# Hybrid encoder layer on eight cores: the second segment's q in two halves of columns, and the bias table in four transfers of all 128 rows

## The chip, the cores and the metric

The kernel runs on the 8 NeuronCores of one Trainium2 chip. The metric is the device time in microseconds (us) of the slowest core. The cores share no data: each computes 2048 of the 16384 tokens, and reads 128 tokens more on either side.

## The reference

One encoder layer: a pre-norm, one projection, windowed attention beside pooling, gates, an output projection, a post-norm and a residual.

```
h = rmsnorm(x, pre_norm_g)
q, k, v, g_a, u_p, g_p = split(h @ w_in)            # 512, 128, 128, 512, 512, 512 columns
s = q k^T / 8 + rel_bias[t5_bucket(key - query)]    # 8 q heads, 2 kv heads, |key - query| <= 128
p = exp(s - m) / (sum exp(s - m) + exp(sink - m))
a = (p v) * silu(g_a)
y = (centred mean of u_p over 2/4/8/16 tokens - u_p) @ pool_w * pool_scale * silu(g_p)
out = x + rmsnorm([a | y] @ w_out, post_norm_g)
```

Masked keys get -1e30. `x` is 16384 x 1024 in float32, `w_in` 1024 x 2304, `w_out` 1024 x 1024.

## The kernel before

A core holds 18 x tiles of 128 tokens (0 to 17; tiles 0 and 17 are the neighbours') and works through four segments of 512 tokens, 16 query blocks and 64 pairs of block and head couple. Every engine runs one program made from one list of steps, `ORDER_TEXT`. Each engine takes from it the steps that concern it, in that order, and semaphores do the rest. So the place of a word in the list is the place of an instruction in each engine's queue.

The words that matter here. `xq.e`: ScalarE squares x tile e; `xr.e`: GpSimd makes its 1/rms (two small instructions, `sb_r` and `sb_rstd`); `xs.e`: VectorE scales it into `sb_xb`; `xt.e`: TensorE transposes it into PSUM (L542) and VectorE copies it to `sb_hT`. `cast.j`: ScalarE and GpSimd turn half of a 512 KB weight tile each into bf16 (casts 0 and 1 are k and v, 2 to 5 q, 6 to 9 u, then the gates). `k`, `v`, `q`, `u`, `ga`, `gp`: eight matmuls per group of columns (L553, L562, L586), and the copy out of PSUM by ScalarE. `qj` is q of the first segment, taken weight tile by weight tile (L574). `qk.b.c`: scores of block b, head couple c (L615), bias added and maximum found by VectorE (L833), exp by ScalarE (L760). `pt`, `pv`, `on`: transpose of P, times v, normalization. `warm.n`: n small matmuls on the identity that keep TensorE busy (L590). `bias`: GpSimd prepares `mneg` (the key mask) and two sink columns of the bias table B. Each projection group and each transpose takes one of five PSUM banks, in the order of the list.

The SP queue issues nearly all DMAs. Its first ones stand in `FRONT_TEXT`: `slot.i` is load i of the ring of six x tiles (slot.0 to slot.9 are x tiles 0 to 9), `early.j` weight tile j, `bias.i` a piece of the bias table. A load into a slot in use waits for the tile before it there to be consumed.

The bias table: TensorE multiplies a one-hot matrix with `rel_bias`, ScalarE copies the 128 x 257 result to `tab` in SBUF and issues its store to DRAM (`tab_scr`, sixteen copies that are each shifted by one element, semaphore `scr`); then 16 transfers bring it back skewed into B, 16 rows each, eight for the head couples 0 and 1 (`hank0`) and eight for 2 and 3 (`hank1`). VectorE waits for `hank0` ahead of the first pair's scores, and for `hank1` ahead of the third's:

```
                if n in (1, 3):
                    dve.wait_ge(sig[f"hank{n // 2}"], 128)
                if n == 1:
                    dve.wait_ge(sig["pool_bias"], 2)
```

## Time and profile before

| | us |
|---|---|
| three runs, slowest core | 268.14, 269.33, 269.34; median 269.33 |
| the profiled execution, its own time | 270.4 |
| its span on the slowest core (core 1), first to last instruction | 269.3 |
| spans of all eight cores | 264.5 to 269.3 |
| TensorE busy on core 1 | 248.2 (92% of the span) |
| VectorE, ScalarE, GpSimd busy | 181.4, 180.1, 147.0 |

The span is 1.1 us shorter than the execution's own time. Busy time is an average over the whole span. The core's 16 DMA engines are busy from about 7 us on, and TensorE is busy without a break from about 43 us.

### The profile page before, as it was taken

How to read it: one execution, taken by the hardware profiler on the slowest of the kernel's cores; microseconds unless marked ns; L12 is line 12 of the kernel's file. 1: busy time of each engine (PE TensorE's matmuls, PEld its weight loads, DVE VectorE, ACT ScalarE, POOL GpSimd, SP SyncE). 2: the span in 40 equal slices, each digit the busy share in tenths (PEclk: the TensorE clock that was granted, in tenths of full speed). 3: DMA queues.
4: the chain of work that ended last, by engine and by line, in shares of the span. 5: the costliest groups of instructions: out<-in, count | busy, mean ns of one | idle time of the engine just before them, and what ended most of it. 6: DMA issues, size and time to landing. Idle time of an engine off the chain costs nothing.

```text
span 269.3 us, 7597 instructions; the slowest of 8 cores (264.5 to 269.3 us)
## 1 busy us (share of the span) xinstructions
PE 248.2 (92%) x2042; PEld 146.8 (54%) x2042; DVE 181.4 (67%) x455; ACT 180.1 (67%) x462; POOL 147.0 (55%) x201
## 2 busy tenths in 40 slices
...
GB/s 142 301 304 315 275 245 328 314 57 154 253 349 244 229 44 276 120 167 178 234 83 108 100 122 274 227 146 224 216 62 167 39 215 157 64 213 218 237 125 187
DMA packets 55258, 51.94 MB, mean 193 GB/s; under 512 B 40561, under 2 KB 43282, under 8 KB 55218
## 3 DMA queue, kind: packets, MB, share of 16 engines
...
q14 instruction: 22, 0.18, 0.3%
...
## 4 chain that ended last, share of the span: by engine, by line
PE 84%; DMA 5%; SPq 5%; issue 2%; DVE 2%; ACT 1%; POOL 1%; DVEq 0%; ACTq 0%; POOLq 0%
PE ring L586 38%; PE ring L673 20%; PE sS L615 8%; DMA sb_slots<-x_ext 5%; PE ob L638 4%; SPq L430 4%; PE ring L562 3%; PE ring L542 2%; PE ring L553 2%; PE ring L625 2%; PE ring L646 1%; PE ring L656 1%; SPq L439 1%; PE ob L590 1%; DVE sb_xb L792 1%
## 5 line engine op out<-in xcount | busy, mean ns | idle before, releaser
L586 PE MATMUL ring<-sb_hT,sb_Win_b 128*128 128x512 bf16 (+4 forms) x608 | 111.6, 334 | 0.1
L760 ACT ACTIVATE sb_P<-sb_sc,sb_nm 128x385 bf16<-128x385 f32 x128 | 77.9, 610 | 38.3 <-DVE sb_nm L833 29.9
L833 DVE CUSTOM_DVE_ANT_0 sb_sc<-sS,sb_B 128x385 f32<-128x385 f32 x128 | 66.3, 555 | 31.0 <-PE sS L615 19.0
L586 PEld LDWEIGHTS ring<-sb_hT,sb_Win_b 128*128 128x128 bf16 x608 | 53.7, 98 | 45.3 <-issue 1.1
L673 PE MATMUL ring<-sb_Wout_b,sb_G 128*128 128x512 bf16 x256 | 60.5, 379 | 0.1
L673 PEld LDWEIGHTS ring<-sb_Wout_b,sb_G 128*128 128x128 bf16 x256 | 24.1, 98 | 25.2 <-issue 0.4
L1038 POOL TENSOR_TENSOR sb_slots<-sb_os,sb_slots 128x1024 f32<-128x1024 f32 x14 | 33.3, 2391 | 0.0
L615 PE MATMUL sS<-sb_kz,sb_qT 128*128 128x384 bf16 x128 | 32.2, 330 | 0.0
L932 POOL TENSOR_SCALAR sb_r<-sb_ms 128x1 f32<-128x1 f32 x15 | 4.5, 300 | 48.3 <-ACT sb_junk L766 48.2
L766 ACT ACTIVATE sb_junk<-ring 128x512 bf16<-128x512 f32 x32 | 18.9, 589 | 13.0 <-PE ring L673 11.7
L695 ACT ACTIVATE sb_junk<-sb_slots 128x1024 bf16<-128x1024 f32 x18 | 19.0, 1054 | 8.3 <-DMA sb_slots<-x_ext 8.0
L809 DVE SCALAR_TENSOR_TENSOR sb_G<-sb_tt,ring 128x512 bf16<-128x512 f32 x32 | 21.4, 682 | 4.6 <-ACT sb_tt L739 4.6
L760 ACT ACTIVATION_READ_ACCUMULATOR sb_P<-sb_sc,sb_nm 128x1 f32 x128 | 24.0, 187 | 0.0
L998 POOL TENSOR_TENSOR sb_ta<-sb_upT 128x527 f32<-128x527 f32 x16 | 17.5, 1093 | 11.8 <-ACT sb_upT L747 6.0
L896 DVE SCALAR_TENSOR_TENSOR sb_os<-ring,sb_rstd,sb_gpost 128x512 f32<-128x512 f32 x30 | 21.1, 744 | 3.7 <-POOL sb_rstd L934 3.6
L739 ACT ACTIVATE sb_tt<-ring 128x512 f32<-128x512 f32 x32 | 18.5, 582 | 5.4 <-PE ring L586 5.2
L926 POOL TENSOR_SCALAR sb_r<-sb_ms 128x1 f32<-128x1 f32 x18 | 4.4, 245 | 30.8 <-ACT sb_junk L695 30.3
L638 PEld LDWEIGHTS ob<-sb_v,sb_PT 128*128 128x128 bf16 x384 | 17.0, 98 | 6.1
L638 PE MATMUL ob<-sb_v,sb_PT 128*128 128x64 bf16 x384 | 19.0, 193 | 0.0
L862 DVE TENSOR_TENSOR sb_onorm<-ob,sb_rden 128x512 bf16<-128x512 f32 x16 | 11.1, 692 | 11.0 <-PE ob L638 6.2
L792 DVE TENSOR_SCALAR sb_xb<-sb_slots,sb_rstd 128x1024 bf16<-128x1024 f32 x10 | 7.6, 761 | 14.2 <-PE ring L574 8.0
L542 PE MATMUL ring<-sb_ident,sb_xb 128*128 128x128 bf16 x144 | 12.6, 242 | 4.2 <-DVE sb_xb L792 3.0
...
## 6 DMA issues: line engine op xcount, KB each, us to landing
...
sb_B<-tab_scr SPq DMA_DIRECT2D x16, 68.0 KB, 8.3
sb_os<-w_in SPq DMA_DIRECT2D x2, 512.0 KB, 13.0
```

The lines of the kernel that those rows point to most:

```text
L586: m = pe.matmul(bank(tok)[:, off:off + m_], lhsT=Win_b[:, dk, wcol:wcol + 128], rhs=hT[:, dk, col:col + m_], start=(dk == 0), stop=(dk == 7))
L615: m = pe.matmul(sS[:, g, 1 - g:385 - g], lhsT=qT[s % 2][:, c, (b % 4) * 128:(b % 4 + 1) * 128], rhs=kz[:, g, b * 128:b * 128 + 384], start ...
L638: m = pe.matmul(ob[:, h * 64:(h + 1) * 64], lhsT=PT[:, (n - 1) % NPT, 3 * g + j, :], rhs=v[:, (b + j) % RING_V, 64 * g:64 * g + 64], start ...
L673: m = pe.matmul(bank(tok), lhsT=lhs, rhs=Wout_b[:, ek, half * 512:(half + 1) * 512], start=(ek == 4), stop=(ek == 3))
L695: act.activation(out=junk[:], in_=slot(("xs", e)), func=AF.Square, scale=1.0 / 32.0, accum_out=ms[:, e:e + 1]).then_inc(sig["act_sq"], 1)
L739: act.activation(out=tt[:, (n - 1) % 2, :], in_=bank(tok), func=AF.Tanh, scale=0.5).then_inc(sig["act_tanh"], 1)
L760: act.activation(out=P[:, (n - 1) % 3, 31 + 385 * g:416 + 385 * g], in_=sc[:, g, :], func=AF.Exp, bias=nm[:, g:g + 1], scale=-1.0, accum_o ...
L766: act.activation(out=junk[:, 0:512], in_=bank(tok), func=AF.Square, scale=1.0 / 32.0, accum_out=ms2[:, t, half:half + 1]).then_inc(sig["ac ...
L809: dve.scalar_tensor_tensor(out=G[s % 2][:, c + (4 if which == "gp" else 0), :], in0=tt[:, (n - 1) % 2, :], scalar=1.0, in1=bank(tok[1:]), ...
L833: dve.tensor_tensor_reduce(out=sc[:, g, :], in0=sS[:, g, 0:385], in1=Bf[:, bias0(c, g):bias0(c, g) + 385][:, ::-1], scale=-1.0, scalar=3e3 ...
L896: dve.scalar_tensor_tensor(out=os_[:, t % 2, cols], in0=bank(("oh", t, half)), scalar=rstd2[:, t:t + 1], in1=gpost[:, cols], op0=ALU.mult, ...
L1038: pool.tensor_tensor(out=slot(tok), in0=os_[:, t % 2, :], in1=slot(tok), op=ALU.add).then_inc(sig["pool_res"], 1)
```

## The change

q of the second segment (`q.1.c`, 512 columns, x tiles 5 to 8) is split into `qa.1.c` (the 256 columns of tiles 5 and 6) and `q.1.c` (those of tiles 7 and 8). Each half is a group of eight matmuls in a bank of its own, with a copy of its own. `qa.1.0` stands ahead of x tile 8's transpose, and `qa.1.1` to `qa.1.3` behind the first pair's scores.

The bias table is stored with copies of 8 x 400 elements instead of 8 x 512, with its margins of -1e30 (a second small store of 16 x 112), and comes back in four transfers of all 128 rows x 800 elements (the last 784): in all 4 x 400 KB where it was 16 x 68 KB. They stand behind x tile 9 and the first weights of u. VectorE no longer fills B with -1e30; it copies the sink columns itself, two small copies ahead of the first and of the third pair's scores. The list of steps is written anew up to the first pair of block 3; from `qk.3.1` on it is the same.

```diff
-TAB_COPY = 8 * 512 + 128
+TAB_COPY = 8 * 400 + 128
@@ ORDER_TEXT
-warm.8.0 xr.0 xq.0 xq.1 xs.0 xs.1 xs.2 xt.0 xt.1 xs.3 xq.2 xq.3 warm.8.1 xt.2 xt.3 xs.4 xr.1 xr.2 warm.8.2 xq.4 xr.3 cast.0 warm.8.3 xr.4 cast.1
+xs.0 bias xs.1 warm.8.0 warm.8.1 xt.0 xt.1 xs.2 xr.0 xr.1 xq.0 xr.2 xt.2 xq.1 xq.2 xr.3 xr.4 warm.8.2 xq.3 xq.4 warm.8.3 cast.0 cast.1 cast.2 xs.3
...
-qk.0.0 q.1.0 xs.9
+qk.0.0 q.1.0 xs.9 qa.1.1 qa.1.2 qa.1.3
@@ FRONT_TEXT
-slot.0 slot.1 slot.2 slot.3 slot.4 early.0 early.1 early.2 early.3 early.4 early.5 slot.5 slot.6 slot.7 slot.8 bias.0 bias.1 bias.2 bias.3 slot.9 bias.4 bias.5 bias.6 bias.7
-    early.6 bias.8 bias.9 bias.10 bias.11 bias.12 bias.13 early.7 bias.14 bias.15 early.8 poolw.0 early.9
+slot.0 slot.1 slot.2 slot.3 slot.4 early.0 early.1 early.2 early.3 early.4 early.5 slot.5 slot.6 slot.7 slot.8 slot.9 early.6 bias.0 bias.1 bias.2
+    early.7 early.8 bias.3 early.9 poolw.0
@@ load_bias
-            k, rows = i // 8, i % 8 * 16
-            c0 = 112 - rows
-            sp.dma_start(out=B[rows:rows + 16, 4 * k:4 * k + 4, c0:c0 + 272],
-                         in_=bass.AP(tab_scr.tensor, k * 2048 + 128, [[TAB_COPY, 16], [512, 4], [1, 272]])).then_inc(sig[f"hank{k}"], 16)
+            w = 784 if i == 3 else 800
+            sp.dma_start(out=Bf[:, 800 * i:800 * i + w],
+                         in_=bass.AP(tab_scr.tensor, 16 + 800 * i, [[16, 8], [TAB_COPY, 16], [1, w]])).then_inc(sig[f"hank{i // 2}"], 16)
@@ pe_program
+                n_cols = 512
+                if kind == "q" and s == 1:
+                    c0, n_cols = c0 + 256, 256
...
+            elif kind == "qa":
+                s, c = tok[1], tok[2]
+                wait_w_in("q")
+                pe.wait_ge(sig["dve_hT"], 4 * s + 3)
+                wait_bank(tok)
+                for off, col, m_ in ht_pieces((4 * s + 1) * 128, 256):
+                    for dk in range(8):
+                        m = pe.matmul(bank(tok)[:, off:off + m_], lhsT=Win_b[:, dk, c * 128:(c + 1) * 128], rhs=hT[:, dk, col:col + m_], start=(dk == 0), stop=(dk == 7))
@@ act_program
-                    act.dma_start(out=bass.AP(tab_scr.tensor, 128, [[TAB_COPY - 1, 16], [512, 8], [1, 288]]), in_=tab[:, 112:400]).then_inc(sig["scr"], 16)
+                    act.dma_start(out=bass.AP(tab_scr.tensor, 128, [[TAB_COPY - 1, 16], [400, 8], [1, 400]]), in_=tab[:, 112:512]).then_inc(sig["scr"], 16)
+                    act.dma_start(out=bass.AP(tab_scr.tensor, 16, [[TAB_COPY - 1, 16], [1, 112]]), in_=tab[0:16, 0:112]).then_inc(sig["scr"], 16)
@@ dve_program
-        dve.memset(B[:], NEG).then_inc(sig["dve_b"], 1)
...
-                    dve.wait_ge(sig[f"hank{n // 2}"], 128)
-                if n == 1:
-                    dve.wait_ge(sig["pool_bias"], 2)
+                    k = n // 2
+                    dve.wait_ge(sig[f"hank{k}"], 32)
+                    if k == 0:
+                        dve.wait_ge(sig["ld_sink"], 32)
+                    dve.tensor_copy(out=B[:, 4 * k:4 * k + 2, 384], in_=sinkb[:, 2 * k:2 * k + 2]).then_inc(sig["dve_sink"], 1)
+                    dve.tensor_copy(out=B[:, 4 * k + 1:4 * k + 3, 399], in_=sinkb[:, 4 + 2 * k:6 + 2 * k]).then_inc(sig["dve_sink"], 1)
```

Three places show how the instructions move. The first is GpSimd's queue at its start, before the change; behind its memsets (`sb_upT`, the margins of the table) stand the 1/rms of the first x tiles (L926 and L928), and `mneg` (L949) only behind the first weights of q.

```order
L911 MEMSET sb_upT 128x15
L912 MEMSET sb_upT 128x16
L926 TENSOR_SCALAR sb_r<-sb_ms 128x1
L928 TENSOR_TENSOR sb_rstd<-sb_r,sb_nhalf 128x1
...
L922 TENSOR_SCALAR sb_Win_b<-sb_Wout_b,sb_gpre 128x512
L949 TENSOR_SCALAR sb_mneg<-sb_tb 128x256
L951 COPY sb_B<-sb_sinkb 128x2x2
```

The same place with the change.

```order
L932 MEMSET sb_upT 128x127
L933 MEMSET sb_upT 128x128
L970 TENSOR_SCALAR sb_mneg<-sb_tb 128x256
L947 TENSOR_SCALAR sb_r<-sb_ms 128x1
L949 TENSOR_TENSOR sb_rstd<-sb_r,sb_nhalf 128x1
```

`mneg`, which waits for the transfers of the sink logits and of the key mask (`ld_sink`), now stands ahead of the first 1/rms.

The second is TensorE's queue between the first segment's q and the second pair's scores, before the change: L590 is the warm-up, L542 a transpose of an x tile, L553 k of tiles 4 and 5, L562 v of them, L615 and L618 scores and mask, L586 q of the second segment.

```order
L590 MATMUL ob<-sb_ident 128x128 x8
L542 MATMUL ring<-sb_ident,sb_xb 128x128 x8
L590 MATMUL ob<-sb_ident 128x128 x32
L542 MATMUL ring<-sb_ident,sb_xb 128x128 x8
L553 MATMUL ring<-sb_hT,sb_Win_b 128x256 x8
L542 MATMUL ring<-sb_ident,sb_xb 128x128 x16
L562 MATMUL ring<-sb_Win_b,sb_hT 128x128 x16
...
L586 MATMUL ring<-sb_hT,sb_Win_b 128x512 x8
```

The same stretch with the change; L596 is `qa`, L587 the second half, L540 the transposes, L600 the warm-up.

```order
L600 MATMUL ob<-sb_ident 128x128 x40
L540 MATMUL ring<-sb_ident,sb_xb 128x128 x24
L551 MATMUL ring<-sb_hT,sb_Win_b 128x256 x8
L596 MATMUL ring<-sb_hT,sb_Win_b 128x256 x8
L540 MATMUL ring<-sb_ident,sb_xb 128x128 x8
L560 MATMUL ring<-sb_Win_b,sb_hT 128x128 x16
...
L587 MATMUL ring<-sb_hT,sb_Win_b 128x256 x8
L596 MATMUL ring<-sb_hT,sb_Win_b 128x256 x24
```

All 40 warm-up matmuls now stand ahead of tile 5's transpose, k and the first `qa` fill the place ahead of tile 8's, and four half groups (1.0 to 1.3) stand between the first and the second pair's scores where one whole group stood.

The third is the SP queue behind x tile 4 and the weights of k, v and q: before the change, and with it.

```order
L439 DMA sb_slots<-x_ext 128x1024 x4
L453 DMA sb_B<-tab_scr 16x4x272 x4
L439 DMA sb_slots<-x_ext 128x1024
L453 DMA sb_B<-tab_scr 16x4x272 x4
L430 DMA sb_G<-w_in 128x2x512
L453 DMA sb_B<-tab_scr 16x4x272 x6
L430 DMA sb_G<-w_in 128x2x512
```

```order
L439 DMA sb_slots<-x_ext 128x1024 x5
L430 DMA sb_G<-w_in 128x2x512
L452 DMA sb_B<-tab_scr 128x1x800 x3
L430 DMA sb_G<-w_in 128x2x512 x2
L452 DMA sb_B<-tab_scr 128x1x784
L430 DMA sb_G<-w_in 128x2x512
L484 DMA sb_ta<-pool_w 128x4x128
```

X tile 9 and the first weights of u no longer stand behind pieces of the table; the pool weights moved behind the last weights of u.

## Rows read from the trace of the kernel before

**Rows 1.** Spans and mean granted TensorE clock of three cores.

```profile
core 0: 266.2 us, clock 0.997
core 1: 269.3 us, clock 0.989
...
core 4: 268.0 us, clock 0.999
```

**Rows 2.** Chain that ended last, core 1: start us, us, what.

```profile
13.74 14.21 DMA sb_slots<-x_ext
...
38.12 1.01 PE ring L542 x8
```

**Rows 3.** Windows of core 1: busy us (instructions) by engine, PEclk, DMA share, GB/s.

```profile
31.00:38.00 7.00, 4.48 (x64) 3.87 (x64) 3.35 (x6) 4.87 (x11) 2.37 (x6) 1.00 1.07 246
38.00:41.50 3.50, 3.38 (x29) 3.07 (x30) 1.83 (x4) 1.31 (x3) 1.35 (x3) 0.51 1.06 260
41.50:53.40 11.90, 11.90 (x89) 6.67 (x88) 6.18 (x20) 10.17 (x25) 5.05 (x14) 1.00 1.02 327
```

**Rows 4.** TensorE's timeline, core 1: start us, us, engine, line, operation, [idle before].

```profile
19.15 2.09 PE L553 MATMUL ring<-sb_hT,sb_Win_b 128*128 128x512 bf16 x8 [0.37 <-ACT sb_Win_b L710]
...
31.97 1.95 PE L590 MATMUL ob<-sb_ident 128*128 128x128 bf16 x32
...
34.52 1.04 PE L553 MATMUL ring<-sb_hT,sb_Win_b 128*128 128x256 bf16 x8
...
41.48 1.89 PE L586 MATMUL ring<-sb_hT,sb_Win_b 128*128 128x512 bf16 x8
43.21 0.33 PE L615 MATMUL sS<-sb_kz,sb_qT 128*128 128x384 bf16 x1
...
53.38 1.89 PE L586 MATMUL ring<-sb_hT,sb_Win_b 128*128 128x512 bf16 x8
```

**Rows 5.** Waits of TensorE, core 1: us in total, times, longest.

```profile
PE ring L542 <- DVE sb_xb L792: 3.0, 4, 1.3
```

**Rows 6.** TensorE's timeline, core 0.

```profile
37.46 0.61 PE L542 MATMUL ring<-sb_ident,sb_xb 128*128 128x128 bf16 x8 [1.58 <-DVE sb_xb L792]
...
39.25 1.89 PE L586 MATMUL ring<-sb_hT,sb_Win_b 128*128 128x512 bf16 x8
```

**Rows 7.** TensorE's timeline, core 4.

```profile
36.66 0.61 PE L542 MATMUL ring<-sb_ident,sb_xb 128*128 128x128 bf16 x8 [1.12 <-DVE sb_xb L792]
...
50.59 1.89 PE L586 MATMUL ring<-sb_hT,sb_Win_b 128*128 128x512 bf16 x8
```

**Rows 8.** GpSimd's timeline, core 1.

```profile
9.37 0.22 POOL L926 TENSOR_SCALAR sb_r<-sb_ms 128x1 f32<-128x1 f32 x1 [6.65 <-ACT sb_junk L695]
9.74 0.57 POOL L928 TENSOR_TENSOR sb_rstd<-sb_r,sb_nhalf 128x1 f32<-128x1 f32 x1
...
22.04 0.40 POOL L949 TENSOR_SCALAR sb_mneg<-sb_tb 128x256 bf16<-128x256 f32 x1
```

**Rows 9.** ScalarE's timeline, core 1.

```profile
3.46 0.59 ACTq L685 DMA_DIRECT2D sb_tb<-kmask_ends  x1
...
42.10 0.62 ACT L760 ACTIVATE sb_P<-sb_sc,sb_nm 128x385 bf16<-128x385 f32 x1 [0.79 <-DVE sb_nm L833]
...
49.95 1.17 ACT L716 CAST sb_kz<-ring 64x512 bf16<-64x512 f32 x2
...
51.63 0.71 ACT L710 ACTIVATE sb_Win_b<-sb_G,sb_gpre 128x512 bf16<-128x512 f32 x1
```

**Rows 10.** DMA issues, core 1: KB each, median us from issue to landing.

```profile
sb_B<-tab_scr SPq DMA_DIRECT2D x16, 68.0 KB, 8.3
...
sb_upT<-onehot ACTq DMA_DIRECT2D x1, 64.0 KB, 8.2
...
sb_tb<-rel_bias_x ACTq DMA_DIRECT2D x1, 16.0 KB, 6.2
```

**Rows 11.** The SP queue's timeline, core 1.

```profile
36.30 2.19 SPq L430 DMA_DIRECT2D sb_G<-w_in  x1
```

More of the change, by code:

```diff
@@ L67 @@
 ORDER_TEXT = """
-warm.8.0 xr.0 xq.0 xq.1 xs.0 xs.1 xs.2 xt.0 xt.1 xs.3 xq.2 xq.3 warm.8.1 xt.2 xt.3 xs.4 xr.1 xr.2 warm.8.2 xq.4 xr.3 cast.0 warm.8.3 xr.4 cast.1
-    cast.2 k.0 xt.4 bias cast.3 cast.4 v.0 qj.0 cast.5 xs.5 xq.5 qj.1 qj.2 xr.5 qj.3 xr.6 xr.7 warm.8.4 xt.5 warm.8.5 warm.12.6 q.0.0 xs.6 xs.7 q.0.1
-    xq.6 xq.7 xr.8 xq.8 warm.12.7 q.0.2 q.0.3 xs.8 xt.6 k.1 xt.7 xt.8 xq.9 v.1
-qk.0.0 q.1.0 xs.9
-qk.0.1 xt.9 xr.9 pt.0.0 q.1.1 cast.6 cast.7
-qk.0.2 cast.8 k.2 pv.0.0 q.1.2 cast.9
-qk.0.3 q.1.3
@@ L83 @@
-qk.3.0 gp.0.2 wout.3 wout.4 post.0.2 dt.3.0 pp.0.1 dt.3.1 pv.2.0 pt.2.2 pt.2.3 pv.2.1
+xs.0 bias xs.1 warm.8.0 warm.8.1 xt.0 xt.1 xs.2 xr.0 xr.1 xq.0 xr.2 xt.2 xq.1 xq.2 xr.3 xr.4 warm.8.2 xq.3 xq.4 warm.8.3 cast.0 cast.1 cast.2 xs.3
+    cast.3 xs.4 xt.3 xt.4 k.0 cast.4 cast.5 xq.5 qj.0 qj.1 xr.5 v.0 qj.2 qj.3 xq.6 xr.6 warm.8.4 warm.8.5 q.0.0 xs.5 xs.6 xs.7 xq.7 xr.7 q.0.1 q.0.2
+    warm.12.6 warm.12.7 xt.5 xq.8 xt.6 xt.7 xs.8 k.1 qa.1.0 q.0.3 xr.8 xt.8 xq.9 v.1 xr.9 cast.6
+qk.0.0 q.1.0 xs.9 qa.1.1 qa.1.2 qa.1.3
@@ new lines @@
+qk.0.1 cast.7 cast.8 pt.0.0 xt.9 q.1.1 q.1.2
+qk.0.2 k.2 cast.9 pv.0.0
+qk.0.3 q.1.3 pt.0.1 pt.0.2
+qk.1.0 u.0.0 edge uh wa.0.0.0 cast.10 cast.11
+qk.1.1 cast.12 cast.13 u.0.1 pv.0.1 pv.0.2
+qk.1.2 pt.0.3 u.0.2 pv.0.3 yt.0.0 pt.1.0 wa.0.1.0 wa.0.1.1 cast.14 pt.1.1
+qk.1.3 u.0.3 on.0 ga.0.0 yt.0.1
+qk.2.0 gate.ga.0.0 gate.ga.0.1 ga.0.1 wa.0.2.0 wa.0.2.1 wa.0.2.2 cast.15 cast.16 cast.17
+qk.2.1 yt.0.2 pt.1.2 ga.0.2 ga.0.3 pt.1.3 pt.2.0 wout.0 wa.0.3.0 wa.0.3.1 wa.0.3.2 wa.0.3.3
+qk.2.2 gate.ga.0.2 gate.ga.0.3 gate.gp.0.0 gate.gp.0.1 pt.2.1 gp.0.0 gp.0.1
@@ L84 @@
+qk.2.3 post.0.0 pv.1.0 pv.1.1 yt.0.3 v.2 pv.1.2 pv.1.3 uc.1 on.1 wout.1 wout.2 u.1.0
+qk.3.0 gp.0.2 post.0.1 wout.3 wout.4 post.0.2 dt.3.0 pp.0.0 pp.0.1 dt.3.1 pv.2.0 pt.2.2 pt.2.3 pv.2.1
 qk.3.1 wa.1.0.0 wa.1.1.0 wa.1.1.1 yt.1.0 u.1.1 gp.0.3 gate.gp.0.2 gate.gp.0.3 ot.0 pv.2.2 on.2 u.1.2 pv.2.3
@@ L173, in bank_freed @@
     n = NTH[tok]
-    return {"k": ("act_k", 2 * n), "v": ("act_v", n), "q": ("act_q", n), "u": ("act_u", n), "uh": ("dve_uh", n),
+    return {"k": ("act_k", 2 * n), "v": ("act_v", n), "q": ("act_q", n), "qa": ("act_q", n), "u": ("act_u", n), "uh": ("dve_uh", n),
             "ga": ("dve_gate", n), "gp": ("dve_gate", n), "post": ("dve_post", n),
```

47 lines of the change are left out of this document (22 added, 25 removed).

## Prediction

> **What bounds the kernel now.** I read the spans of the cores first, because the slowest one is the time: core 1 with 269.3 us, core 4 with 268.0, core 0 with 266.2 [rows 1]. Then the chain that ended last. From about 43 us on it is TensorE nearly alone. Ahead of that it hangs on the loads of the x tiles: a transfer issued at 13.74 us lands 14.21 us later, and the last of these tiles, x tile 8, is transposed at 38.12 after 1/rms and scaling [rows 2]. So the time is (when TensorE gets its full supply) plus (a fixed amount of matmuls). I measure the first part at one mark: the start of the first u group (`u.0.0`), at 53.38 us on core 1 [rows 4]. It stands behind all of the second segment's q and the first block's scores, so the work ahead of it is the same before and after. Behind the mark core 1 needs 269.3 - 53.4 = 215.9 us, core 4, whose mark is at 50.59 [rows 7], 268.0 - 50.6 = 217.4. From `qk.3.1` on the list is the same, and I take these remainders as fixed.
>
> Core 1 loses two things ahead of the mark. TensorE waits 3.0 us in four gaps for scaled x tiles [rows 5], and is busy only 4.48 of the 7 us from 31 to 38 [rows 3]. Then its granted clock is 0.51 from 38 to 41.5, the lower level of 1.2 GHz, and 1.00 behind it [rows 3]. Tile 8's transpose to the first q group takes 41.48 - 38.12 = 3.36 us there [rows 2, 4], on core 0, with no such drop, 39.25 - 37.46 = 1.79 [rows 6]: the half clock costs 1.6 us.
>
> **The split of q.** A group of eight matmuls of 512 columns takes 1.89 us, one of 256 columns 1.04 [rows 4]; these last to the end of the final matmul, which overlaps the next start. At most 4 x (2.08 - 1.89) = 0.8 us is added. The group of 512 begins at 41.48 and what follows at 43.21, 1.73 later, so 0.16 of the 1.89 is overlap. With the same overlap each half costs 0.88, and the sum is 4 x (2 x 0.88 - 1.73) = 0.1 us. I take 0.2. In return about 0.9 us of matmuls (`qa.1.0`) and k of tiles 4 and 5 stand in the wait for tile 8. The other three `qa` change nothing in the sum of work, but give TensorE 3 x 0.9 us more to do between the first pair's scores and the second's, about 3.5 us with `q.1.0`, where it had 1.7 with the whole `q.1.0`: the bias table may come later by that much.
>
> **The start of the front.** This is the part that I expect to cost. `mneg` is now GpSimd's first step and waits for `ld_sink`. The mask transfer is issued at 3.46 us [rows 9]; its landing stands in no row. The nearest, small ones of the same queue, take 6.2 and 8.2 us [rows 10], so it lands at 9.7 to 11.7. Behind it come 0.40 us of `mneg`, then the first 1/rms, which began at 9.37 [rows 8]. It is late by 9.7 + 0.4 - 9.4 = 0.7 us to 2.7 us. Queued behind it on GpSimd is every other 1/rms, 9.74 + 0.57 - 9.37 = 0.94 us each; VectorE waits for them with the scaling and TensorE with the transposes. GpSimd catches up (four in a row end at 12.1 + 3.8 = 15.9), but the chain of scaling, transposing and copying through two buffers does not, and x tile 4's transpose now also stands ahead of k. I take the queue's slower row: the first k group starts 2.0 us later than its 19.15 [rows 4], at 21.2; the lower end gives 19.9. TensorE has no other work there, as all matmuls need k's or q's tiles. The loads are hardly touched: a ring slot is freed later, but the queue is full then.
>
> **The sum to the mark.** From 19.15 to 53.38 are 34.2 us on core 1. Take off 2.7 of waits (3.0 less one gap of 0.3 ahead of k), 1.6 of half clock, and 0.4 for x tile 4's transpose, now ahead of k; add 0.2 for the split: 29.7 us of work. The list is nearly gapless now: 40 warm-up matmuls (32 took 1.95 us [rows 4]) and k fill. I leave 0.5 us for tiles 7 and 8, which still need scaling in two buffers. The mark is at 21.2 + 29.7 + 0.5 = 51.4 on core 1, 2.0 us earlier. The other bound is tile 8: from 38.12 the rest was 53.38 - 38.12 - 1.6 = 13.7, now less the `qa.1.0` done and with the split 13.0, so 51.1 at best. With the start bound, a core whose loads were early gains nothing from them. On core 4 the mark was at 50.59; with the same start it goes to 51.4, 0.8 us later, and its span to 217.4 + 51.4 = 268.8. Core 1: 215.9 + 51.4 = 267.3. Core 0: 266.4. The slowest core is then core 4 with 268.8, where it was core 1 with 269.3: 0.5 us less. That is against the profiled execution, whose own time of 270.4 is 1.1 above its span and as much above the median of 269.33. From the median, 269.33 - 0.5 = 268.8 us.
>
> **The bias table.** 4 x 400 KB = 1.64 MB replace 16 x 68 KB = 1.11 MB. At 246 GB/s, the rate while the pieces were under way, and 327, the rate without most of them [rows 3], the old ones cost 3.4 to 4.5 us of the queue and the new ones 5.0 to 6.7. The last u weights, issued at 36.30 [rows 11], are cast at 51.63 + 0.71 = 52.3 [rows 9] and the mark was 1.0 behind. In the forecast the larger pieces run at the better rate and cost 1 us more, made up by the pool weights that moved behind. The removed fill of B lay in VectorE's idle start: nothing. The four small copies of sinks, about 0.2 us each by GpSimd's small ones, hide under TensorE's 3.5 us of q. The fewer issues on SP save nothing, since its queue was full.
>
> **Rivals.** (1) The late start is absorbed, because the mask lands early or TensorE's warm-ups only shrink. Then tile 8 bounds: core 4's rest behind it, 50.59 - 36.66 = 13.9 [rows 7], loses 0.7, and its span goes to 267.3; core 1 gains 2.3 and stands at 267.0. The slowest is 2.0 us lower than 269.3: 267.3. For it speaks that the transfers of x tile 5 and on set the pace at 28 us anyway; against it that TensorE had hardly a gap from k to the end of q.
> (2) The table is late: slower. The four transfers read eight blocks of sixteen rows. If the outermost eight spreads them over eight DMA engines instead of sixteen, their 1.64 MB go at 123 to 164 GB/s: 10 to 13 us on these engines, 5.5 to 9 more than before, and both halves of the table and u's last weights wait behind. From the table's second half ScalarE needs exp (1.2 us for a pair [rows 9]), k's copy (1.17) and the last cast (0.71) ahead of the mark, with waits about 4.2 us. It decides from a landing at 51.4 - 4.2 = 47.2 on; two us later gives a mark of 53.4, 2.0 above the forecast: 270.8.
> The Trainium skill has such a rule, in "DMA: Bandwidth & Descriptors", on why a DMA increments its semaphore by 16: a transfer issued so runs on the largest number of engines up to 16 that divides the outermost dimension of both sides. By that rule it is eight here (8 and 128) and rival 2's figures hold; no row here shows such a transfer. It is one reason that this rival has no small chance.
> (3) The clock comes up later, since TensorE has less to do ahead of 20 us: up to 3.4 us of k at 1.2 GHz, 1.7 us more: 270.5.
> (4) The new list only moves the gaps, and another core falls to the half clock: no change, 269.3.
>
> **Numbers.** Forecast 268.8: 0.38 (by itself 268.0 to 269.8). Rival 1: 0.28. Rival 2: 0.18. Rival 3: 0.07. Rival 4: 0.09. About 0.5%, 1.3 us, is what a measurement can tell from no change. Faster by more than that: rival 1 and a little of the forecast, 0.32. Slower: rivals 2 and 3 and a trace of 4, 0.26. Within: 0.42. The range goes from 0.4 below rival 1 to rival 2's price: 266.9 to 270.8.
>
> **What would show it.** In the profile after: GpSimd's first `sb_r` at about 12 us; k's first group at about 21 (not 19.9 or earlier: rival 1); no second stretch of half clock near 38 to 41; `u.0.0` near 51.4 on all cores; core 4 or its like slowest. A wait of VectorE's first or third pair for DMA, or of TensorE for ScalarE between 43 and 53 us, is rival 2. The forecast is wrong if the remainders behind the mark are not 215 to 217.5.

## The result, and the profile after

The changed kernel is slower: 279.12 us median of four runs (278.51 to 279.76) against 268.74 of the kernel before on the same chip (267.62 to 269.34), a ratio of 1.038, with an interval from 1.034 to 1.042. The prediction said 268.8 and at most 270.8. Its profiled execution took 279.76 us, 1.3 more than its span.

The spans of the cores, after, which answer to [rows 1]; no core is left below 273.

```profile
core 0: 277.2 us, clock 0.987
...
core 2: 273.2 us, clock 0.996
...
core 4: 277.4 us, clock 0.993
...
core 6: 278.5 us, clock 0.986
```

The head of the page after, with the chain that ended last by engine and by line.

```profile
span 278.5 us, 7612 instructions; the slowest of 8 cores (273.2 to 278.5 us)
...
PE 57%; DMA 25%; issue 5%; SPq 4%; ACT 3%; DVE 3%; POOL 1%; ACTq 1%; DVEq 0%; POOLq 0%
PE ring L587 24%; PE ring L683 16%; DMA sb_B<-tab_scr 8%; DMA sb_PT<-sb_P 7%; PE sS L625 6%; DMA sb_slots<-x_ext 3%; DMA y<-sb_slots 3%; PE ob L648 3%; DMA tab_scr<-sb_upT 3%; PE ring L635 2%; ACT sb_P L778 2%; SPq L430 2%; PE ring L560 1%;
```

Where the chain was TensorE nearly alone behind the front, two kinds of transfers now stand in it: the bias table with 8% and the DMA transposes of P with 7%. The first was a rival of the prediction. The second stands in none of its parts.

TensorE's timeline of core 6 after, the answer to [rows 4].

```profile
22.07 1.67 PE L551 MATMUL ring<-sb_hT,sb_Win_b 128*128 128x512 bf16 x7 [0.51 <-issue]
...
37.70 1.04 PE L596 MATMUL ring<-sb_hT,sb_Win_b 128*128 128x256 bf16 x8
38.69 0.61 PE L540 MATMUL ring<-sb_ident,sb_xb 128*128 128x128 bf16 x8
...
44.75 0.32 PE L625 MATMUL sS<-sb_kz,sb_qT 128*128 128x384 bf16 x1 [0.63 <-DVE sb_nm L854]
...
54.27 0.32 PE L625 MATMUL sS<-sb_kz,sb_qT 128*128 128x384 bf16 x1 [2.99 <-DVE sb_nm L854]
...
57.86 2.54 PE L587 MATMUL ring<-sb_hT,sb_Win_b 128*128 128x512 bf16 x8
```

VectorE's timeline of the same core: what it waited for ahead of the first and of the third pair.

```profile
43.16 0.17 DVE L847 COPY sb_B<-sb_sinkb 128x2 f32<-128x2 f32 x1 [3.07 <-DMA sb_B<-tab_scr]
...
53.04 0.17 DVE L847 COPY sb_B<-sb_sinkb 128x2 f32<-128x2 f32 x1 [5.03 <-DMA sb_B<-tab_scr]
```

GpSimd's timeline of the same core, the answer to [rows 8].

```profile
11.34 0.41 POOL L970 TENSOR_SCALAR sb_mneg<-sb_tb 128x256 bf16<-128x256 f32 x1 [8.43 <-DMA sb_tb<-kmask_ends]
11.83 0.22 POOL L947 TENSOR_SCALAR sb_r<-sb_ms 128x1 f32<-128x1 f32 x1
```

The DMA issues of the page after, the answer to [rows 10]; the last column, where there is one, is the median from issue to landing.

```profile
sb_G<-w_in SPq DMA_DIRECT2D x4, 512.0 KB, 19.9
...
sb_B<-tab_scr SPq DMA_DIRECT2D x3, 400.0 KB
```

Read in order: the first 1/rms began at 11.83, as forecast (about 12), and k's first group at 22.07 where 21.2 stood. The half group of q (L596) lies ahead of tile 8's transpose without a gap. But VectorE waited 3.07 us for the table's first half and 5.03 for the second, TensorE 0.63 and 2.99 for VectorE, and the mark came at 57.86, not at 51.4. Behind the mark core 6 took 278.5 - 57.9 = 220.6 us. So two of the prediction's quantities failed on this core: the mark by 6.5 us, and the remainder, which it had called fixed at 215 to 217.5, by 3.1 to 5.6.

### The profile page after: what moved, and what is told of

It reads as the page before. It is cut to its first block, busy times and chain, and to the rows that moved or that the text cites. A ratio compares the mean times of both kernels' runs of the same rounds, so it can differ in the third digit from the quotient of the medians.

```text
span 278.5 us, 7612 instructions; the slowest of 8 cores (273.2 to 278.5 us)
## 1 busy us (share of the span) xinstructions
PE 248.9 (89%) x2046; PEld 149.2 (54%) x2074; DVE 180.6 (65%) x458; ACT 179.0 (64%) x466; POOL 148.2 (53%) x199
## 4 chain that ended last, share of the span: by engine, by line
PE 57%; DMA 25%; issue 5%; SPq 4%; ACT 3%; DVE 3%; POOL 1%; ACTq 1%; DVEq 0%; POOLq 0%
PE ring L587 24%; PE ring L683 16%; DMA sb_B<-tab_scr 8%; DMA sb_PT<-sb_P 7%; PE sS L625 6%; DMA sb_slots<-x_ext 3%; DMA y<-sb_slots 3%; PE ob L648 3%; DMA tab_scr<-sb_upT 3%; PE ring L635 2%; ACT sb_P L778 2%; SPq L430 2%; PE ring L560 1%; SPq L452 1%; PE ring L551 1%
## 5 line engine op out<-in xcount | busy, mean ns | idle before, releaser
L587 PE MATMUL ring<-sb_hT,sb_Win_b 128*128 128x512 bf16 (+5 forms) x596 | 106.8, 329 | 2.0 <-DVE sb_G L826 0.9
L854 DVE CUSTOM_DVE_ANT_0 sb_sc<-sS,sb_B 128x385 f32<-128x385 f32 x128 | 67.0, 555 | 27.1 <-PE sS L625 16.6
L587 PEld LDWEIGHTS ring<-sb_hT,sb_Win_b 128*128 128x128 bf16 x608 | 53.9, 98 | 45.5 <-issue 4.1
L683 PE MATMUL ring<-sb_Wout_b,sb_G 128*128 128x512 bf16 x244 | 58.4, 379 | 0.9 <-issue 0.3
L826 DVE SCALAR_TENSOR_TENSOR sb_G<-sb_tt,ring 128x512 bf16<-128x512 f32 x32 | 21.4, 682 | 6.3 <-ACT sb_tt L757 6.3
L757 ACT ACTIVATE sb_tt<-ring 128x512 f32<-128x512 f32 x32 | 18.6, 583 | 5.1 <-PE ring L587 4.3
L648 PEld LDWEIGHTS ob<-sb_v,sb_PT 128*128 128x128 bf16 x384 | 16.7, 98 | 6.4 <-issue 0.6
L809 DVE TENSOR_SCALAR sb_xb<-sb_slots,sb_rstd 128x1024 bf16<-128x1024 f32 x10 | 7.7, 777 | 18.6 <-POOL sb_rstd L949 16.1
L648 PE MATMUL ob<-sb_v,sb_PT 128*128 128x64 bf16 x384 | 18.6, 193 | 0.5 <-DVE sb_onorm L883 0.4
L625 PEld LDWEIGHTS sS<-sb_kz,sb_qT 128*128 128x128 bf16 x128 | 11.0, 99 | 11.6 <-issue 5.2
## 6 DMA issues: line engine op xcount, KB each, us to landing
sb_slots<-w_in SPq DMA_DIRECT2D x8, 512.0 KB, 12.1
```

The costliest lines, as they stand in the source:

```text
L587: m = pe.matmul(bank(tok)[:, off:off + m_], lhsT=Win_b[:, dk, wcol:wcol + 128], rhs=hT[:, dk, col:col + m_], start=(dk == 0), stop=(dk == 7))
L625: m = pe.matmul(sS[:, g, 1 - g:385 - g], lhsT=qT[s % 2][:, c, (b % 4) * 128:(b % 4 + 1) * 128], rhs=kz[:, g, b * 128:b * 128 + 384], start ...
L648: m = pe.matmul(ob[:, h * 64:(h + 1) * 64], lhsT=PT[:, (n - 1) % NPT, 3 * g + j, :], rhs=v[:, (b + j) % RING_V, 64 * g:64 * g + 64], start ...
L683: m = pe.matmul(bank(tok), lhsT=lhs, rhs=Wout_b[:, ek, half * 512:(half + 1) * 512], start=(ek == 4), stop=(ek == 3))
L757: act.activation(out=tt[:, (n - 1) % 2, :], in_=bank(tok), func=AF.Tanh, scale=0.5).then_inc(sig["act_tanh"], 1)
L826: dve.scalar_tensor_tensor(out=G[s % 2][:, c + (4 if which == "gp" else 0), :], in0=tt[:, (n - 1) % 2, :], scalar=1.0, in1=bank(tok[1:]), ...
```

## One ledger for all runs

Every kernel below is read in the prediction's own quantities, each the mean over the eight cores of its profiled execution: the start of k's first group and of the first u group (the mark) on TensorE's timeline, what is left from the mark to the end of the span, and of that the time of block 6, from VectorE's 49th to its 57th scores instruction of 128 (there are eight in a block). The ratio is that of timed runs to runs of before on the same chip.

| kernel | ratio [interval] | k | mark | block 6 | behind the mark |
|---|---|---|---|---|---|
| before | 1 | 18.7 | 51.3 | 15.0 | 215.4 |
| after | 1.038 [1.034, 1.042] | 23.5 | 57.4 | 16.7 | 219.1 |
| e1 after, table on sixteen | 1.027 [1.021, 1.032] | 23.5 | 54.3 | 17.6 | 219.4 |
| e2 e1, mask later | 1.025 [1.019, 1.031] | 21.3 | 53.6 | 17.1 | 218.7 |
| e3 before, new table | 1.020 [1.014, 1.026] | 18.6 | 57.9 | 14.7 | 215.5 |
| e4 after, old table | 1.030 [1.024, 1.036] | 23.2 | 53.4 | 18.5 | 220.5 |
| e5 before, 66 instructions more | 1.006 [1.002, 1.010] | 18.3 | 51.4 | 15.3 | 216.4 |
| e6 e1, whole q | 1.016 [1.008, 1.024] | 23.2 | 54.6 | 14.9 | 215.6 |
| e7 e1, 190 instructions more | 1.016 [1.008, 1.023] | 23.3 | 54.4 | 14.7 | 216.4 |
| e8 before, new table on sixteen | 1.011 [1.004, 1.018] | 18.9 | 53.9 | 14.8 | 216.1 |
| e9 before, 96 instructions more | 1.006 [1.002, 1.009] | 18.5 | 51.3 | 15.3 | 216.8 |
| e10 before, mask first | 1.005 [1.002, 1.009] | 21.7 | 53.0 | 15.0 | 215.6 |
| e11 new list alone, mask later | 1.008 [1.005, 1.012] | 21.4 | 53.1 | 15.2 | 216.0 |
| e12 before, one q group halved | 1.007 [1.004, 1.010] | 18.7 | 53.8 | 14.8 | 215.7 |
| e13 e12, copy ahead | 0.997 [0.993, 1.000] | 18.9 | 51.5 | 15.1 | 215.7 |
| e14 after, 190 instructions more | 1.027 [1.022, 1.032] | 23.7 | 59.3 | 14.8 | 216.2 |
| e15 before, 256 instructions more | 0.999 [0.996, 1.002] | 19.3 | 51.8 | 15.0 | 216.0 |
| e16 e11, warm-ups behind | 1.008 [1.005, 1.011] | 21.5 | 52.5 | 15.4 | 216.6 |
| e17 e13, 236 instructions more | 1.004 [1.002, 1.007] | 19.0 | 52.0 | 14.9 | 216.3 |
| e18 e13 again | 1.001 [0.998, 1.003] | 18.9 | 51.5 | 15.1 | 215.6 |

## Experiments: the table, the list, the halves

**e1: sixteen in the outermost dimension.** The same elements, written so that sixteen divides the outermost dimension of both sides.

```diff
-in_=bass.AP(tab_scr.tensor, 16 + 800 * i, [[16, 8], [TAB_COPY, 16], [1, w]])
+in_=bass.AP(tab_scr.tensor, 16 + 800 * i, [[8, 16], [TAB_COPY, 8], [1, w]])
```

> The changed kernel with one edit: the four table transfers read 16 blocks of 8 rows instead of 8 blocks of 16 rows (same bytes, same packets, same places). Theory A, the table's transfers run on eight of the sixteen DMA engines and hold up everything behind them: both halves of the table land by about 42 and 47 us instead of 43 and 53, the last weights of u by 49 instead of 54, the first u group starts near 52 instead of 58, and the time falls from 279 to 269 to 271. Theory B, the larger size of the transfers (1.6 MB for 1.1) or the new list of steps is the cause: the time stays above 276.

In this and the next expectations theory A is the eight engines, and theory B the size or the list. The ratio fell from 1.038 to 1.027, and the mark from 57.4 to 54.3. The direction is theory A's, but the time stayed at 276.9 us, above theory B's 276, where A had 269 to 271: the eight engines are a part of the loss and not the whole. VectorE's timeline of core 6 in e1: its waits for the table are 0.27 and 0.68 where they were 3.07 and 5.03.

```profile
41.24 0.17 DVE L847 COPY sb_B<-sb_sinkb 128x2 f32<-128x2 f32 x1 [0.27 <-DMA sb_B<-tab_scr]
...
48.14 0.17 DVE L847 COPY sb_B<-sb_sinkb 128x2 f32<-128x2 f32 x1 [0.68 <-DMA sb_B<-tab_scr]
```

The windows of core 6 from 40 to 55 us, after and then e1: busy us of TensorE, its weight loads, VectorE, ScalarE and GpSimd, granted clock, DMA share, GB/s.

```profile
40.00:55.00 15.00, 10.48 (x96) 7.61 (x95) 5.52 (x20) 7.86 (x23) 3.61 (x7) 1.00 0.90 229
```

```profile
40.00:55.00 15.00, 14.64 (x155) 11.29 (x154) 9.82 (x31) 13.67 (x37) 5.73 (x15) 1.00 1.04 303
```

All transfers together moved 229 GB/s with eight in the outermost dimension and 303 with sixteen, and TensorE was busy 10.48 and 14.64 us of 15. No view names the engine of a packet, but the table's 3200-byte packets can be counted: in e3 below (before's list, eight) never more than 8 were under way at once on core 0, in e8 (the same with sixteen) up to 11; in after mostly 8 and at most 11 on core 6, in e1 up to 19. The rule that the prediction names beside rival 2, from the Trainium skill ("DMA: Bandwidth & Descriptors", why a DMA increments its semaphore by 16), agrees with that.

**e2: the mask later.** e1 with `bias` moved from GpSimd's head behind `cast.2`.

> As the one before (16 blocks), and GpSimd's mask step moved from the head of its queue to behind the first weights of q, as before the change. If the late start of the front costs what the prediction said (k's first group 2 us late), this is 0.5 to 1.5 us faster than the kernel with 16 blocks alone; k's first group starts near 19 to 20 us instead of 22. If the x tiles behind bound the mark anyway, no difference beyond 0.3 us.

k's first group came 2.2 us earlier, the mark 0.7, and the ratio moved by 0.002, less than the intervals tell apart. So the late start is mostly absorbed in the new list.

**e3: only the new table.** Before's list and whole q, with the table in its new form, eight outermost.

```diff
 (before's ORDER_TEXT, four transfers of eight blocks at the pieces' places)
+slot.8 bias.0 slot.9 bias.1 early.6 bias.2 early.7 bias.3 early.8 poolw.0 early.9
```

> The kernel before with its own list of steps and whole q, but the new table: four transfers of 128 rows (8 blocks of 16 rows), one where each group of pieces stood. Theory A: slower than before by 4 to 10 us, 273 to 279, with the halves of the table landing past 43 and 48 us. Theory B (the new list is the cause): within 1.5 us of before.

1.020, so the new table alone, in the old list, costs half as much as the whole change. The mark goes to 57.9, and behind it nothing changes (215.5).

**e4: only the list and the halves.** After's list and half groups, with before's sixteen pieces of sixteen rows.

> The changed list of steps and the halves of q, with the table of before: 16 transfers of 16 rows in the new places (twelve behind the first weights of u, four ahead of the last). Theory A: 267.5 to 270, that is the prediction's sum without the table. Theory B, if the list is the cause: 276 or more; if the size is, as theory A.

1.030, although the table was there in time. The mark is 53.4, 2.1 above before's, and then comes what none of the theories had: 220.5 us behind the mark, 5 more than before, 3.5 of them in block 6, far behind `qk.3.1`, from where on the lists are the same. e3 has none of this. So it comes with the list or the halves, not with the table.

## Experiments: block 6

In block 6 ScalarE's exp waits for DMA transposes of P, issued on SP's queue, since it writes P into the buffer that they read. A core makes 48 of these transposes. In the first six traces (before to e4) 38 of the 48 can be compared with themselves: in 37 of the 38 the median time from issue to landing is longer where one 16 KB packet of the queue "q8 instruction" fell between the two, by 0.9 us in the middle. A transfer that takes long also catches a packet more easily, so this alone shows no cause. There are 18 such packets (0.29 MB) in a run. That made a new **theory A**: the packets fetch TensorE's instructions, the halves add some 64 instructions ahead, so the later fetches come earlier, and in block 6 they fall into the transposes. **Theory B**: the list leaves another state of loads and casts behind.

**e5: more instructions in before.** 33 tiny matmuls at TensorE's head, where it is idle until about 10 us. e9 is the same with 48, e15 with 128, e7 and e14 with 95, e17 with 118.

```diff
+        pe.wait_ge(sig["pool_ident"], 3)
+        for _ in range(33):
+            pe.matmul(ob[0:32, 0:32], lhsT=ident[:, 0:32], rhs=ident[:, 0:32], start=True, stop=True)
         pe.wait_ge(sig["ld_e"], 32)
```

> The kernel before with 33 tiny matmuls (32 columns) more at the head of TensorE's program, where it idles until about 10 us; nothing else changes. Theory A: block 6 (VectorE's first scores of it to its first scores of block 7) takes 17 to 19 us instead of 14.7 with the new list because 16 KB instruction fetches now fall into the DMA transposes of P there, which land 1.5 us later each; the fetches sit at fixed counts of TensorE's instructions, and the halves of q add about 64 of these. By A these 66 instructions alone raise block 6 from 14.7 to 17 or more on most cores, the start is unchanged, and the time goes to 271 to 273. Theory B (block 6 is slower because of what the new list leaves over: another state of x loads, casts and weights): nothing changes, 14.7 in block 6, time as before within 0.5%.

1.006, where B had no change beyond 0.5%. But only core 0 had block 6 at 18.6; two cores had 15.1 and 15.5, five 14.7 to 14.8. That is A's direction, but 0.4 us on the mean of block 6 where A had 2 or more on most cores.

**e6: whole q in the new list.** e1 without the words `qa`, with q's groups whole where the second halves stood.

> The new list with the table on sixteen engines, and q of the second segment whole again (the four first halves are gone, the whole groups stand where the second halves stood). Theory A (instruction fetches): some 64 instructions of TensorE fewer, so block 6 is back at 14.7 to 15.5 from 16.7 to 18.9, and the time is 2 to 3.5 us under the new list with halves (276.9), about 274. Theory B (the list's leftovers): block 6 stays at 16.7 or more, and the time is within 1 us of 276.9. Up to the mark q as a whole gives about 0.5 to 1 us back or takes it in both.

Block 6 is back at 14.9 and 215.6 are left behind the mark; the ratio falls from 1.027 to 1.016. So the list by itself does not lengthen block 6.

**e7: the halves kept, more instructions.** e1 with 95 tiny matmuls, all done long before 10 us, as TensorE's timeline of core 0 shows.

```profile
2.59 2.70 PE L516 MATMUL ob<-sb_ident 128*32 128x32 bf16 x95 [2.59 <-POOL sb_ident L932]
9.48 2.04 PE L518 MATMUL ring<-sb_upT,sb_tb 32*128 32x512 f32 x2 [4.20 <-DMA sb_upT<-onehot]
```

> The new list with halves and the table on sixteen engines, with 95 tiny matmuls (190 instructions) more at the head of TensorE's program. With the 64 or so of the halves that makes 256, one fetch of 16 KB more, so that the later fetches stand where they stood before the change. Theory A: block 6 back at 14.7 to 15.5, time 2 to 3.5 us under 276.9, unless the tiny matmuls last beyond 10 us and delay the start by some tenths. Theory B: block 6 at 16.7 or more, 276.9 or a little above.

Nothing is taken away, 190 instructions are added in idle time, and the kernel gets faster, from 1.027 to 1.016. The two intervals just touch (1.021 to 1.032, 1.008 to 1.023), but the traces leave no doubt: block 6 falls from 17.6 to 14.7 on the mean of the cores, what is behind the mark from 219.4 to 216.4, and the start and the mark stay. By chance core 0 of both runs issues the same transfers between 130 and 137 us at the same times to 0.04. SP's timeline, e1 and then e7:

```profile
130.58 2.67 SPq L491 DMA_TRANSPOSE sb_PT<-sb_P  x2
133.35 0.52 SPq L459 DMA_DIRECT2D y<-sb_slots  x1
```

```profile
130.62 2.65 SPq L491 DMA_TRANSPOSE sb_PT<-sb_P  x2
133.37 0.52 SPq L459 DMA_DIRECT2D y<-sb_slots  x1
```

The DMA of that window by queue, and the issues with their median time to landing, e1 and then e7:

```profile
q1 hardware_dynamic: 1802, 0.94, 104.7%
q14 instruction: 2, 0.02, 2.7%
q8 instruction: 1, 0.02, 1.0%
...
sb_slots<-x_ext SPq DMA_DIRECT2D x1, 512.0 KB, 4.3
y<-sb_slots SPq DMA_DIRECT2D x1, 512.0 KB, 6.4
sb_PT<-sb_P SPq DMA_TRANSPOSE x3, 6.5
```

```profile
q1 hardware_dynamic: 1967, 1.14, 96.8%
q14 instruction: 2, 0.02, 1.0%
...
sb_slots<-x_ext SPq DMA_DIRECT2D x1, 512.0 KB, 4.2
y<-sb_slots SPq DMA_DIRECT2D x1, 512.0 KB, 5.2
sb_PT<-sb_P SPq DMA_TRANSPOSE x3, 5.3
```

With the one q8 packet in the window the transposes take 6.5 us in the median, without it 5.3, and the store 6.4 against 5.2. Singly the three transposes take 7.2, 6.5 and 6.4 us with it and 5.1, 5.3 and 6.7 without, so the third gained nothing. The packet itself takes 1.0% of sixteen engines' 7 us, that is 1.1 us of one engine: about what the transfers lose. That would fit a transfer whose last part waits for this one engine, which no view shows. The two small fetches of q14 are in both windows, but take 2.7% of the engines' time with the q8 packet and 1.0% without it. The next scores of a block show the end of it; VectorE's timeline, e1 and then e7, the first scores of block 6 and of block 7:

```profile
128.79 0.55 DVE L854 CUSTOM_DVE_ANT_0 sb_sc<-sS,sb_B 128x385 f32<-128x385 f32 x1
...
147.26 0.56 DVE L854 CUSTOM_DVE_ANT_0 sb_sc<-sS,sb_B 128x385 f32<-128x385 f32 x1 [1.72 <-PE sS L625]
```

```profile
129.08 0.55 DVE L857 CUSTOM_DVE_ANT_0 sb_sc<-sS,sb_B 128x385 f32<-128x385 f32 x1
...
144.34 0.56 DVE L857 CUSTOM_DVE_ANT_0 sb_sc<-sS,sb_B 128x385 f32<-128x385 f32 x1 [0.85 <-PE sS L628]
```

18.5 and 15.3 us. ScalarE's waits of core 0 from 128 to 150 us (us in total, times, longest), e1 and then e7:

```profile
ACT sb_P L778 <- DMA sb_PT<-sb_P: 7.2, 2, 4.7
```

```profile
ACT sb_P L781 <- DMA sb_PT<-sb_P: 4.8, 2, 2.6
```

That the delays of several transposes add up, each being issued late behind the one before, is how I read the 3.2 us on the block; it was not measured step by step.

All 160 core traces of the twenty kernels in the ledger can be sorted by this. Take the first two transposes of block 6, from the issue of the first to the landing of the second. In 30 traces a q8 packet began within 4 us of that issue: block 6 took 15.1 to 19.6, 17.2 in the median. In 22 it began later, in 14 of them with less than 1 us left to the landing: 14.7 to 19.4, median 14.9. In 108 there was none: 14.7 to 16.3, median 14.7. So every block 6 above 16.3 us had the packet in this place, but a packet there does not always cost, and up to 1.6 us come without it.

**e9 and e15: how many.** e9 puts 96 instructions ahead.

> The kernel before with 48 tiny matmuls (96 instructions) at the head of TensorE's program, where 33 left the fetches 8 to 9 us ahead of block 6 on seven cores (block 6 at 14.7 to 15.5) and 10.6 us ahead on core 0 (block 6 at 18.6). Theory A (fetches inside the transposes): with 15 more the fetches stand 10 to 11 us ahead of block 6 and 4 to 5 us behind its start on all cores, as in the new list with halves, and block 6 takes 16.7 or more on most cores; spans 268.5 to 272, time 271 to 273. Theory C (the 18.6 of core 0 was chance, and the new list needs something else for it): block 6 stays at 14.7 on most cores and the time is within 0.7% of before.

1.006. All eight cores had block 6 at 15.1 to 15.9, none at 16.7, and blocks 7 and 8 together 0.4 to 0.9 above before's 27.8. Theory A's forecast of 16.7 and more failed here: the fetch fell about 1.7 us behind the start of block 6, before its first transpose was issued. So the price depends on where in the block the fetch falls. e15 puts 256 ahead.

> The kernel before with 128 tiny matmuls (256 instructions, as many as one fetch of 16 KB brings if an instruction has 64 bytes) at the head. It is the control for the runs with 33 and 48. Theory A: the fetches stand again where they stood, 5 to 6 us ahead of block 6 and 8 to 9 us behind its start, block 6 at 14.7 on most cores, the time as before within 0.3%. Rival: tiny matmuls cost by themselves, whatever their number: 0.6% or more above before.

0.999: with 256 more the time is as before. Tiny matmuls do not cost by their number, and the pattern repeats with 256 instructions: the q8 packets are 18 in before, e5 and e9, and 19 in e7, e14, e15 and e17. From the pages of before and of e15 (packets, MB, share):

```profile
q8 instruction: 18, 0.29, 0.4%
```

```profile
q8 instruction: 19, 0.31, 0.6%
```

The Trainium skill ("Runtime: NRT & Kernel Launch", instruction fetch mechanics) has blocks of 16 KiB with 256 instructions, fetched ahead over a DMA queue, and calls the cost of crossing one mostly hidden. Size and period agree with the traces. The cost agrees only for TensorE, which is busy 5.00 of the 5 us from 133 to 138 around the fetch on core 0 of e1. For the transposes it is not hidden, as e7 and e14 show, and there the measurement decides.

**e14: the changed kernel itself, with 190 more.**

> The changed kernel itself with 95 tiny matmuls (190 instructions) at the head of TensorE's program. Theory A: the later instruction fetches come where they came before the change, block 6 falls from 15.8 to 17.5 us to 14.7 to 15.3, and the ratio to before from 1.038 to 1.027 to 1.033. Theory B (with the table on eight engines something else holds block 6): the ratio stays at 1.036 to 1.040.

1.027 from 1.038, block 6 at 14.8, 216.2 behind the mark. So a good quarter of the loss (0.011 of 0.038) was this. Its mark, 59.3, is later than after's; that the ratio fell all the same speaks for A. Block 6 gives 2.0 us back. A second such place is block 9: 14.6 us in after, 13.7 in before and 13.9 in e14. What falls together there was not looked at.

## Experiments: the start and the half group

**e10: mask first, alone.** Before with `bias` at the head of the list.

> The kernel before with one word moved: the key mask and the sink columns stand at the head of GpSimd's queue. By the prediction's step on the start the first 1/rms is late by 1 to 4 us (it was at 9.4 us) and so is the first group of k, whose start moves from 17.4 to 19.2 to 20 to 22; tile 8 is bound by its load, so little of that reaches the mark: 0 to 1 us, the time within 0.5% of before. If the late start passes on whole, the mark and the time are 1.5 to 3 us later.

k's first group is 3.0 us late (21.7 for 18.7), and the mark 1.7 against that of e9 on the same chip: 1.005. The expectation had 0 to 1: more of it passed on.

**e11: the list alone, with the mask later.** Whole q, old table pieces.

> The new list alone: whole q, the table in the old sixteen pieces at the new places, the mask behind the casts of v and q. Block 6 at 14.7 to 15.5 by theory A. If the late start was the new list's only cost in front, the mark is within 1 us of before's (49 to 53 us) and the time 269 to 270. If the order of x tiles 5 to 8 behind 40 warm-ups costs by itself (the transpose of tile 5 at 33 to 35 us where it was at 31.2), the mark is 1.5 to 3 us later and the time 270.5 to 272.

1.008, the mark at 53.1, 1.8 above e9's. VectorE's timelines from 33 us on, e9 and then e11, core 0: in e11 tile 8 is scaled at 38.27 where it was at 36.37, since three copies of transposes stand ahead of it, and these waited for the 40 warm-ups.

```profile
36.37 0.75 DVE L795 TENSOR_SCALAR sb_xb<-sb_slots,sb_rstd 128x1024 bf16<-128x1024 f32 x1 [1.27 <-POOL sb_rstd L931]
37.04 1.88 DVE L802 COPY sb_hT<-ring 128x1024 bf16<-128x1024 bf16 x3
```

```profile
36.47 1.88 DVE L813 COPY sb_hT<-ring 128x1024 bf16<-128x1024 bf16 x3
38.27 0.74 DVE L806 TENSOR_SCALAR sb_xb<-sb_slots,sb_rstd 128x1024 bf16<-128x1024 f32 x1
```

**e16: 24 of the 40 warm-ups behind tile 5's transpose, tile 8's scaling ahead of tile 7's copy.**

```diff
-warm.12.6 warm.12.7 xt.5 xq.8 xt.6 xt.7 xs.8 k.1
+xt.5 warm.12.6 warm.12.7 xq.8 xt.6 xs.8 xt.7 k.1
```

> The new list alone, as run before (whole q, old table pieces, mask behind the casts), with 24 of the 40 warm-up matmuls moved behind tile 5's transpose and the scaling of tile 8 ahead of the copy of tile 7. There tile 8 was scaled 1.9 us later than with the old list, behind three copies. If that is the rest of the list's cost in front, the mark is 1 to 2 us earlier than with the new list alone and the time within 0.3% of before or under it; if the cost is in the later start of k, nothing changes.

Tile 8 was scaled at 36.34 on core 0, so the edit did what it should, but the mark moved only by 0.6 and the ratio is 1.008 again. The next wait stood behind it, on VectorE's timeline of that core: the table's first half, which in the new places of the queue comes later.

```profile
36.34 0.74 DVE L806 TENSOR_SCALAR sb_xb<-sb_slots,sb_rstd 128x1024 bf16<-128x1024 f32 x1
...
40.08 0.17 DVE L844 COPY sb_B<-sb_sinkb 128x2 f32<-128x2 f32 x1 [1.33 <-DMA sb_B<-tab_scr]
```

**e8: before with the new table on sixteen engines.** e3 with e1's line.

> The old list and whole q with the new bias table in four transfers of all 128 rows at its old places, written with sixteen in the outermost dimension. If the eight engines were what made this table cost 7 us at the mark, it is now on time: the mark is within 1 us of before's, block 6 at 14.7, time 268 to 270. If the larger table (1.64 MB for 1.11 MB) costs something by itself, x tile 9 and the weights of u are 1 to 2 us later and the time is 270 to 271.

1.011, the mark at 53.9. The time, 3.6 us above before's on this chip, is over both expectations (268 to 270, or 270 to 271). Of the 6.6 us at the mark that the table cost in the old list, 4.0 were the eight engines and 2.6 its size; the prediction had 0 to 1 for the size.

**e12: one half group in before's list.** Only `q.1.0` is split, `qa.1.0` ahead of tile 8's transpose.

```diff
-xs.8 xt.6 k.1 xt.7 xt.8
+xs.8 xt.6 k.1 xt.7 qa.1.0 xt.8
```

> The kernel before with only the first q group of the second segment in halves: its half of tiles 5 and 6 stands ahead of tile 8's transpose, in the wait of 1.1 to 1.6 us for it. By the prediction's reckoning 0.9 us of matmuls move into that wait: the mark is 0.7 to 0.9 us earlier, and some 18 instructions of TensorE more leave the fetches where they are harmless: 268.3 to 268.8 with before at 269.2. Rival: the 18 instructions are enough to bring fetches into the transposes on a core or two, and the slowest core gives the gain back: 269.2 or above.

1.007, and the mark 2.5 us later where 0.7 to 0.9 earlier was expected. TensorE's waits of core 0 from 30 to 50 us (us in total, times, longest) show why: the half group needs the copy of tile 6, which stands behind tile 8's scaling on VectorE, and waits 2.2 us for it.

```profile
PE ring L598 <- DVE sb_hT L818: 2.2, 1, 2.2
```

**e13, e18 and e17: the copy ahead.** `xt.6 xs.8` for `xs.8 xt.6`, measured twice, and once with 118 tiny matmuls.

> The kernel before with the first q group of the second segment in halves, as in the run before this one, but with VectorE's copy of x tile 6 put ahead of its scaling of tile 8. There TensorE waited 2.2 us for this copy. If the half group can be hidden at all, the wait is gone, the first half lies ahead of tile 8's transpose at no cost, and the time is 0.5 to 1 us under before. Rival: the copy in front delays tile 8's scaling by its 0.6 us, which is as much as the half group gives, and the time is within 0.3% of before.

> The same kernel without the padding, on the same chip, beside it: 0.2 to 0.4% under before if the first measurement (0.9966, interval to 1.0003) was no chance.

> The kernel before with the first q group in halves and the copy of tile 6 ahead (0.3% under before in the run before this one), and 118 tiny matmuls (236 instructions) at the head of TensorE's program, so that with the 20 or so of the half group the fetches stand where they stand without both. Theory A: block 6, which took 15.1 to 15.9 us on four cores there, is back at 14.7 to 15.1 on nearly all, and the slowest core is 0.2 to 0.5 us earlier than without the padding: 0.4 to 0.6% under before. Rival: block 6's excess on those cores is chance, and the padding changes nothing: 0.3% under before.

The wait is gone. The first measurement gave 0.997, the second 1.001, so it is no change. The mark is 51.5 with the half group hidden and 51.3 without it: moving the half group into the wait costs nothing here, and gains nothing either. e17 came out at 1.004. Its fetches stood about where they stand in before and its block 6 was at 14.9, so the return expected in block 6 came, and the time did not follow; two of its cores (5 and 6) lost 2.6 and 3.0 us in other blocks, for which I have no cause. No version beats the kernel before.

## Why the prediction was wrong

**The split of q.** In e4, with the old table, 30.2 us lie between k's first group and the mark on the mean of the cores (53.4 - 23.2; on core 0 29.9), where the prediction had 29.7 + 0.5. In part that is luck: with the mask later, k's group comes about 2 us earlier and the mark less than 1 (e2; e11), so this stretch is no fixed sum of work but also holds waits for tiles 7 and 8. The half group lay in the wait for tile 8. But the 0.2 us taken for the split counted matmul time alone. The step missed what the added instructions do elsewhere: about 0.011 of the ratio, 3 us, by e1 against e6 and e7, and by after against e14.

**"From `qk.3.1` on the list is the same, and I take these remainders as fixed."** This step failed, and the prediction had named it as one that would show it wrong. The remainders were 219.1 us on the mean and 216.8 to 220.7 by core, for 215 to 217.5. The same list is not the same timing. One core of before had shown it: core 4's remainder of 217.4 was 1.4 to 2.7 above the others', with block 6 at 16.7 for 14.7, and I took it as that core's nature. The whole forecast of 268.8 is core 4's remainder put on the new mark.

**The start of the front.** Right in kind, sized too small: k's first group 2.0 us late was forecast, 4.8 it was on the mean (23.5 for 18.7). The mask came about when it was expected (first 1/rms at 11.83 for 12.1, 2.5 us late on core 6); what was mis-sized is the step from there to k, for which the prediction has no sum, only the 2.0. Of that the mask alone makes 3.0 (e10); the list has the rest, 2.7 without the mask (e11). The two do not add up to more at the mark, where the mask costs 1.7, the list without it 1.8, and both together 2.1 (e4). So the other bound, 51.1 at best, was also too early: tile 8's scaling behind three copies was missing in it, and e16, which mended that, met the table's first half next.

**The bias table.** The term that failed is that the larger pieces "run at the better rate and cost 1 us more, made up by the pool weights". Rival 2 is what happened, in the mechanism and in the place, but not in the size: its 270.8 was the upper end of the range. Its price was +2.0 at the mark from a landing at 49.2. The second half was there at 53.04 on core 6, and the eight engines cost 3.1 us at the mark (after against e1) or 4.0 (e3 against e8). I gave it a chance of 0.18 although no row spoke against it. The forecast's own term failed also on sixteen engines, where the table costs 2.6 us in the old list and 0.9 in the new one (e1 against e4).

**The sum.** At the mark: 2.1 for list, halves and mask (e4), 0.9 for the table's size (e1 against e4), 3.1 for its eight engines (after against e1). These are steps from before to after, so they add up to 6.1 (57.4 - 51.3) whatever the shares; in another order they are others, as the old list shows, where the table costs 6.6. Behind the mark it is 3.6, of which e14 gives back 2.8. Together 9.7 us on the mean over the cores, 10.4 on the medians of the runs.

**Rivals 1, 3 and 4** did not occur: the start was not absorbed, and on core 6 the granted clock was 1.00 from 22 to 40 us. It was 0.79 there from 54 to 57 us and 0.64 from 57 to 60, behind four microseconds in which TensorE, waiting for the table, was busy 1.28; e1, busy 3.69 in these four, has 1.00 throughout.
